# A norm weight moved into w_out's rows, the gate as one product, the scaled state per head, in a new order of work

### What is the reference?

```python
h = _rms_norm(x, norm_g)
proj = jnp.einsum('bld,de->ble', h, w_in)
q, f, i, z_a, u, v, z_b = jnp.split(proj, splits, axis=-1)
qf = jax.nn.silu(q).reshape(B, L, H_A, DK)
forget = lbr + (1.0 - lbr) * jax.nn.sigmoid(f).reshape(B, L, H_A, DK)
logf = jnp.log(forget)
k = 1.0 - forget
# S_t = diag(f_t) S_(t-1) + k_t v_t^T ;  o_t = S_t^T q_t
o_a, s_new = _hgrn2_chunked(qf, logf, k, i.reshape(B, L, H_A, DV), s0)
o_a = _rms_norm(o_a, hgrn_norm_g.reshape(H_A, DV)).reshape(B, L, D_A)
o_a = o_a * jax.nn.silu(z_a)
u = jax.nn.gelu(u)
v_n = _layer_norm(jax.nn.gelu(v), sgu_ln_g, sgu_ln_b)
sgu = u * _chunk_spatial_mix(v_n, w_s, b_s)
o_b = sgu * jax.nn.silu(z_b)
out = x + jnp.einsum('ble,ed->bld', jnp.concatenate([o_a, o_b], -1), w_out)
y = _rms_norm(out, final_norm_g)
```

### What was edited?

- The heads' norm weight (ghn) is multiplied into the first four blocks of rows of w_out when they are cast; the other four are multiplied by 1.0.
- The gate (mixA) becomes one product of the transposed heads with silu(z_a), over 512 columns, in place of four with ghn as a second factor.
- The scaled state (spb) is written by four multiplications with a column, one per head, in place of one product with a broadcast operand.
- All five engines' lists of steps get a new order.

```diff
@@ -490,18 +490,18 @@
             def I(i):
                 rows(G_I, i, t_I, v_I)
 
-            xT(0), xT(1), xT(SI), F(0, 0), F(0, 1), FS(), Q(0, 0), QS(), prepare(), ZA(0, 0), Q(0, 1), ZA(0, 1), ZAS(), ZBS(), ZB(0, 0), ZB(0, 1)
-            US(), U(0, 0), scores_sample(), U(0, 1), V(0), V(1), V(SI), I(0), xT(2), scores(0), I(1), I(SI), xT(3), F(1, 0), F(1, 1), scores(1)
-            o_u(0), state(1, 0), ZA(1, 0), mix(0), Q(1, 0), Q(1, 1), state(1, 1), onT(0), o_u(1), mix(1), ZA(1, 1), ZB(1, 0), out(0, 0), out(0, 1)
-            ZB(1, 1), onT(1), state(1, 2), xT(4), U(1, 0), U(1, 1), state(1, 3), out(1, 0), V(2), out(1, 1), V(3), xT(5), I(2), I(3)
+            xT(0), xT(1), xT(SI), F(0, 0), F(0, 1), FS(), QS(), Q(0, 0), Q(0, 1), prepare(), ZA(0, 0), ZAS(), ZA(0, 1), ZB(0, 0), ZB(0, 1), ZBS()
+            U(0, 0), US(), U(0, 1), V(0), scores_sample(), V(1), V(SI), I(0), xT(2), scores(0), I(1), I(SI), xT(3), F(1, 0), F(1, 1), scores(1)
+            state(1, 0), o_u(0), ZA(1, 0), Q(1, 0), mix(0), Q(1, 1), state(1, 1), onT(0), o_u(1), ZA(1, 1), ZB(1, 0), mix(1), out(0, 0), out(0, 1)
+            ZB(1, 1), onT(1), state(1, 2), U(1, 0), xT(4), U(1, 1), state(1, 3), out(1, 0), V(2), out(1, 1), V(3), xT(5), I(2), I(3)
             for r in range(2, NR - 1):
                 (a, b), (c, d), (n0, n1), s = TILES[r - 1], TILES[r], following(r), SI if r == SQ else None
                 o_turn(r), mix(s), F(r, 0), scores(a), F(r, 1), scores(b), o_u(a), state(r, 0), ZA(r, 0), onT(s), Q(r, 0), out(s, 0), out(s, 1)
-                Q(r, 1), mix(a), state(r, 1), onT(a), o_u(b), ZA(r, 1), ZB(r, 0), mix(b), out(a, 0), out(a, 1), ZB(r, 1), state(r, 2), onT(b)
-                U(r, 0), xT(n0), U(r, 1), state(r, 3), out(b, 0), V(c), V(d), out(b, 1), I(c), xT(n1), I(d)
-            scores(12), F(7, 0), F(7, 1), scores(13), o_u(12), Q(7, 0), Q(7, 1), ZA(7, 0), mix(12), o_u(13), onT(12), ZA(7, 1), ZB(7, 0), mix(13)
-            out(12, 0), ZB(7, 1), out(12, 1), U(7, 0), onT(13), U(7, 1), out(13, 0), V(14), V(15), out(13, 1), I(14), I(15), scores(14), scores(15)
-            o_u(14), mix(14), onT(14), mix(15), o_u(15), out(14, 0), out(14, 1), onT(15), out(15, 0), out(15, 1)
+                Q(r, 1), onT(a), mix(a), state(r, 1), o_u(b), ZA(r, 1), mix(b), ZB(r, 0), out(a, 0), out(a, 1), ZB(r, 1), state(r, 2), U(r, 0)
+                xT(n0), onT(b), U(r, 1), V(c), out(b, 0), state(r, 3), V(d), out(b, 1), I(c), xT(n1), I(d)
+            scores(12), F(7, 0), F(7, 1), scores(13), o_u(12), Q(7, 0), mix(12), ZA(7, 0), Q(7, 1), onT(12), o_u(13), ZB(7, 0), ZA(7, 1), mix(13)
+            ZB(7, 1), out(12, 0), out(12, 1), onT(13), U(7, 0), U(7, 1), V(14), out(13, 0), V(15), out(13, 1), I(14), I(15), scores(14), scores(15)
+            o_u(14), mix(14), onT(14), o_u(15), mix(15), out(14, 0), out(14, 1), onT(15), out(15, 0), out(15, 1)
@@ -517,7 +517,9 @@
                         e.activation(w_in_sb[:, c, 512 * g:512 * g + 512], wst[k % NSLOT], AF.Copy, scale=ngc[:, c:c + 1]).then_inc(a_cast, 1)
                     else:
                         hf = gi - 7
-                        e.activation(w_out_sb[:, c, 512 * hf:512 * hf + 512], wst[k % NSLOT], AF.Copy).then_inc(a_cast, 1)
+                        w.wait_ge(d_par, 16)
+                        gain = ghn[:, c:c + 1] if c < 4 else 1.0
+                        e.activation(w_out_sb[:, c, 512 * hf:512 * hf + 512], wst[k % NSLOT], AF.Copy, scale=gain).then_inc(a_cast, 1)
 
             def xsq(i):
                 if i is None:
@@ -696,20 +698,20 @@
...
             for r in range(2, NR - 1):
                 z, (a, b), (c, d) = TILES[r - 2][1], TILES[r - 1], TILES[r]
                 (n0, n1), s = following(r), SI if r == SQ else None
-                osq(s), fsq(z), F(r, 0), fsc(z), s0c(r, 0), s0c(r, 1), F(r, 1), osq(a), oq(r, 0), ln(r), ZA(r, 0), fsq(s), Q(r, 0), Q(r, 1)
-                s0c(r, 2), fsc(s), xsq(n0), oq(r, 1), osq(b), s0c(r, 3), ZB(r, 0), ZA(r, 1), exps(r), ZB(r, 1), oq(r, 2), fsq(a), U(r, 0), U(r, 1)
-                fsc(a), oq(r, 3), xsq(n1), gvv(c), gvv(d), vh(c), vh(d)
-            fsq(11), fsc(11), F(7, 0), F(7, 1), osq(12), ln(7), Q(7, 0), osq(13), Q(7, 1), ZA(7, 0), ZA(7, 1), ZB(7, 0), exps(7), ZB(7, 1), U(7, 0)
-            fsq(12), U(7, 1), fsc(12), gvv(14), gvv(15), vh(14), vh(15), fsq(13), osq(14), fsc(13), osq(15), fsq(14), fsc(14), fsq(15), fsc(15)
+                osq(s), fsq(z), F(r, 0), s0c(r, 0), fsc(z), s0c(r, 1), F(r, 1), osq(a), oq(r, 0), ln(r), ZA(r, 0), Q(r, 0), s0c(r, 2), xsq(n0)
+                fsq(s), Q(r, 1), osq(b), fsc(s), oq(r, 1), s0c(r, 3), ZA(r, 1), ZB(r, 0), exps(r), ZB(r, 1), oq(r, 2), fsq(a), U(r, 0), U(r, 1)
+                fsc(a), gvv(c), oq(r, 3), xsq(n1), gvv(d), vh(c), vh(d)
+            fsq(11), fsc(11), F(7, 0), F(7, 1), osq(12), ln(7), Q(7, 0), osq(13), Q(7, 1), ZA(7, 0), ZA(7, 1), ZB(7, 0), exps(7), ZB(7, 1), fsq(12)
+            U(7, 0), U(7, 1), fsc(12), gvv(14), gvv(15), vh(14), vh(15), fsq(13), osq(14), fsc(13), osq(15), fsq(14), fsc(14), fsq(15), fsc(15)
@@ -742,7 +744,9 @@
                         e.tensor_scalar(w_in_sb[:, c, 512 * g:512 * g + 512], wst[k % NSLOT], ngc[:, c:c + 1], None, ALU.mult).then_inc(v_cast, 1)
                     else:
                         hf = gi - 7
-                        e.tensor_copy(w_out_sb[:, c, 512 * hf:512 * hf + 512], wst[k % NSLOT]).then_inc(v_cast, 1)
+                        w.wait_ge(d_par, 16)
+                        gain = ghn[:, c:c + 1] if c < 4 else 1.0
+                        e.tensor_scalar(w_out_sb[:, c, 512 * hf:512 * hf + 512], wst[k % NSLOT], gain, None, ALU.mult).then_inc(v_cast, 1)
 
             def xT(i):
                 if i is None:
@@ -869,8 +873,9 @@
                 w.wait_ge(v_S, i)
                 if i >= 2:
                     w.wait_ge(t_o, i - 1)
-                e.tensor_tensor(Spb[i % 2][:].rearrange("k (h v) -> k h v", h=4), Sst[:].rearrange("k (h v) -> k h v", h=4),
-                                ercol[r % 2][:, :, j:j + 1].to_broadcast([128, 4, 128]), ALU.mult).then_inc(v_Spb, 1)
+                for h in range(4):
+                    op = e.tensor_scalar(Spb[i % 2][:, hs(h)], Sst[:, hs(h)], ercol[r % 2][:, h, j:j + 1], None, ALU.mult)
+                op.then_inc(v_Spb, 1)
 
             def upd(i):
                 r, j = i // 2, i % 2
@@ -940,10 +945,8 @@
                     w.wait_ge(v_cast, NCAST)
                 else:
                     w.wait_ge(a_fsq, y - 1)
-                for h in range(4):
-                    z = szaS[:, h, :] if i == SI else sza[i // 2 % 2][:, h, 128 * (i % 2):128 * (i % 2) + 128]
-                    op = e.scalar_tensor_tensor(mixT[y % 2][:, h, :], onT_ps[:, hs(h)], ghn[:, h:h + 1], z, ALU.mult, ALU.mult)
-                op.then_inc(v_mixA, 1)
+                z = szaS[:] if i == SI else sza[i // 2 % 2][:, :, 128 * (i % 2):128 * (i % 2) + 128]
+                e.tensor_tensor(mixT[y % 2][:, 0:4, :], onT_ps.rearrange("v (h t) -> v h t", h=4), z, ALU.mult).then_inc(v_mixA, 1)
 
             def add(i, hf):
                 if i is None:
@@ -963,23 +966,23 @@
...
             for r in range(2, NR - 1):
                 z, (a, b), (c, d) = TILES[r - 2][1], TILES[r - 1], TILES[r]
                 (n0, n1), s = following(r), SI if r == SQ else None
-                t1f(s), rs(s), spb(a), rf(z), sc(a), khm(r, 0), onn(s), khm(r, 1), sc(b), kks(r), mixA(s), rs(a), upd(a), add(s, 0), onn(a)
-                add(s, 1), snew(r, 0), spb(b), rf(s), t1f(a), mixA(a), snew(r, 1), khm(r, 2), scan(r), rs(b), E(r), onn(b), add(a, 0), t1f(b)
-                add(a, 1), snew(r, 2), mixA(b), xT(n0), rf(a), khm(r, 3), snew(r, 3), add(b, 0), upd(b), bn(c), bn(d), vr(c), add(b, 1), xT(n1)
-                I(c), vr(d), I(d)
-            rf(11), sc(12), spb(12), sc(13), kks(7), rs(12), upd(12), onn(12), spb(13), t1f(12), mixA(12), scan(7), t1f(13), E(7), add(12, 0)
-            rs(13), add(12, 1), onn(13), mixA(13), upd(13), rf(12), add(13, 0), bn(14), bn(15), vr(14), add(13, 1), vr(15), I(14), vout(15), sc(14)
-            spb(14), I(15), sc(15), rf(13), upd(14), rs(14), t1f(14), onn(14), spb(15), mixA(14), upd(15), rs(15), t1f(15), add(14, 0), onn(15)
-            add(14, 1), mixA(15), rf(14), add(15, 0), add(15, 1), rf(15)
+                spb(a), t1f(s), rs(s), rf(z), sc(a), khm(r, 0), khm(r, 1), onn(s), sc(b), kks(r), mixA(s), rs(a), upd(a), add(s, 0), onn(a)
+                snew(r, 0), spb(b), add(s, 1), rf(s), t1f(a), mixA(a), snew(r, 1), khm(r, 2), scan(r), rs(b), E(r), add(a, 0), onn(b), t1f(b)
+                add(a, 1), snew(r, 2), mixA(b), khm(r, 3), xT(n0), rf(a), upd(b), bn(c), add(b, 0), snew(r, 3), add(b, 1), bn(d), I(c), xT(n1)
+                vr(c), vr(d), I(d)
+            rf(11), sc(12), spb(12), sc(13), kks(7), rs(12), upd(12), onn(12), spb(13), t1f(12), mixA(12), scan(7), rs(13), t1f(13), E(7)
```

(39 more changed lines are left out.)

### Where does the old version spend its time?

One profiled execution on the slowest core, in us unless ns is written; L12 is line 12 of the kernel. 1 busy time (PEld: TensorE's weight loads), 2 busy tenths in 40 slices (PEclk: granted clock), 3 DMA queues, 4 the chain that ended last, 5 costly groups with the idle time before them and its releaser, 6 DMA issues.

```text
span 408.0 us, 9013 instructions; the slowest of 8 cores (401.8 to 408.0 us)
## 1 busy us (share of the span) xinstructions
PE 337.6 (83%) x2800; PEld 240.8 (59%) x2824; DVE 261.8 (64%) x631; ACT 268.1 (66%) x524; POOL 210.0 (51%) x183
## 2 busy tenths in 40 slices
PE   0189978488989889988999899999999999986580
PEld 0177865156765767576747674777568748753430
DVE  0348313577856787678767865879478857847850
ACT  2449686747881889279937794587749857684222
POOL 2220070433558148823882378518974893574454
PEclk9998789798999999999999899999999999999586
DMA  7999999964451644514352424301350320130322
GB/s 196 313 247 318 277 239 275 278 214 138 133 164 63 203 145 125 194 65 118 118 168 117 116 93 135 151 0 55 103 208 2 105 104 2 51 106 2 129 78 103
DMA packets 36913, 57.61 MB, mean 141 GB/s; under 512 B 2946, under 2 KB 20226, under 8 KB 36868
## 3 DMA queue, kind: packets, MB, share of 16 engines
q1 hardware_dynamic: 36868, 57.05, 45.1%
HBM read 43.15 MB, written 13.89 MB: 140 GB/s over the span
## 4 chain that ended last, share of the span: by engine, by line
PE 44%; DVE 16%; ACT 13%; issue 13%; DMA 6%; POOL 5%; SPq 1%; POOLq 1%; DVEq 1%; ACTq 0%
PE bank L308 18%; PE bank L453 9%; PE bank L330 9%; DVE bb L781 3%; DMA sza<-w_in 2%; DVE vrs L825 2%; ACT mixT L680 2%; DVE mixT L945 1%; DMA mixT<-w_out 1%; DVE xres L955 1%; SPq L1126 1%; DVE t L929 1%; POOL rso L1076 1%; DVE stat L812 1%; ACT Tt L544 1%
## 5 line engine op out<-in xcount | busy, mean ns | idle before, releaser
L308 PE MATMUL bank<-hT,w_in_sb 128*128 128x256 bf16 x1280 | 155.7, 280 | 4.6 <-DVE hT L760 1.2
L308 PEld LDWEIGHTS bank<-hT,w_in_sb 128*128 128x128 bf16 x1280 | 126.7, 101 | 25.7 <-issue 6.2
L330 PE MATMUL bank<-w_in_sb,hT 128*128 128x512 bf16 x264 | 63.5, 386 | 8.2 <-DVE w_in_sb L742 5.2
L453 PE MATMUL bank<-w_out_sb,mixT 128*128 128x512 bf16 x256 | 60.6, 385 | 4.9 <-DVE mixT L945 1.8
L1076 POOL TENSOR_TENSOR rso<-rso,mhalf 128x4 f32<-128x4 f32 x17 | 20.8, 1225 | 64.6 <-DVE rso L909 64.6
L330 PEld LDWEIGHTS bank<-w_in_sb,hT 128*128 128x128 bf16 x272 | 26.3, 99 | 40.0 <-issue 11.4
L1091 POOL TENSOR_TENSOR xres<-xres,gf_bc 128x1024 f32<-128x1024 f32 x17 | 45.9, 2702 | 4.7 <-ACT xres L687 4.7
L453 PEld LDWEIGHTS bank<-w_out_sb,mixT 128*128 128x128 bf16 x272 | 26.3, 99 | 33.1 <-issue 5.7
L635 ACT ACTIVATE vhat<-gv,vrs 128x512 bf16<-128x512 f32 x16 | 13.0, 812 | 34.5 <-DVE vrs L825 34.5
L955 DVE TENSOR_TENSOR xres<-bank,xres 128x512 f32<-128x512 f32 x34 | 23.3, 686 | 13.7 <-PE bank L453 13.5
L1110 POOL TENSOR_TENSOR mixT<-t,gu 128x512 bf16<-128x512 bf16 x16 | 18.7, 1168 | 23.7 <-DVE t L929 23.5
(11 more groups left out here) (156 smaller groups left out, 670.0 us busy)
## 6 DMA issues: line engine op xcount, KB each, us to landing
xin<-xp SPq DMA_DIRECT2D x16, 512.0 KB, 6.8
xres<-xp SPq DMA_DIRECT2D x16, 512.0 KB, 4.7
yp<-xres SPq DMA_DIRECT2D x16, 512.0 KB, 3.1
xres<-w_in SPq DMA_DIRECT2D x20, 256.0 KB, 9.1
s0buf<-s SPq DMA_DIRECT2D x16, 256.0 KB, 3.6
ss_o<-s0buf SPq DMA_DIRECT2D x16, 256.0 KB, 3.3
mixT<-w_in SPq DMA_DIRECT2D x8, 256.0 KB, 9.9
s0buf<-w_in SPq DMA_DIRECT2D x5, 256.0 KB, 11.2
```

What stands on the lines that cost most here:

```text
L308: mm = e.matmul(banks[bk][:, bl * 256:(bl + 1) * 256], w_in_sb[:, c, col:col + 128], hT[r % 2][:, c, :], start=(c == 0), stop=(c == 7))
L330: mm = e.matmul(banks[bk][:], src[:, c, :], w_in_sb[:, c, 512 * g:512 * g + 512], start=(c == 0), stop=(c == 7))
L453: mm = e.matmul(banks[bk][:], mixT[yo(i) % 2][:, c, :], w_out_sb[:, c, 512 * hf:512 * hf + 512], start=(c == 0), stop=(c == 7))
```

### How long did it take before?

| What | Value |
|---|---|
| time, median of 3 runs | 409.42 us (409.14 to 409.58) |
| the profiled execution: its own time | 410.8 us |
| its span, slowest core (all cores 401.8 to 408.0) | 408.0 us |
| TensorE busy (PE) | 337.6 us, 83% |
| VectorE (DVE) | 261.8 us, 64% |
| ScalarE (ACT) | 268.1 us, 66% |
| GpSimd (POOL) | 210.0 us, 51% |
| chain that ended last, by engine | PE 44%, DVE 16%, ACT 13%, issue 13%, DMA 6%, POOL 5% |

### What was predicted before the run?

TensorE was taken to pace the steady part, weight transfers the start, a serial chain of the last two tiles the end. Gains of 0.9 and 0.4 (1.3 us) plus 0.6 for reordering gave 407.5 us, range 403.5 to 411.5.

### Did it help?

Run time went up by 0.75%.

| | before | changed |
|---|---|---|
| time, median | 409.42 us (409.14 to 409.58) | 413.25 us over all runs; over the four kept 412.8 us (411.04 to 413.25) |
| ratio | 1 | 1.0075, 95% interval 1.0048 to 1.0102 |
| span of the slowest core, profiled run | 408.0 us | 410.3 us |
| median of the cores' spans, die 0 / die 1 | 405.8 / 405.3 us | 406.1 / 404.9 us |
| VectorE busy, slowest core | 261.8 us | 262.6 us |

The change made the kernel slower by 0.75%.

What follows compares the result with a forecast made beforehand.

Steps and rivals of the forecast that it cites:

- As four pieces it should take 1.1 us, if what stretched it spares them.: Last scaled state on VectorE, at the end: four pieces reading one tile and a column take 1.1 us, not 2.45.
- a gain of 0.9 us at the end: Last tiles: with a shorter last state, GpSimd's product ending at 386.42 bounds the start of the product at 387.33.
- the sign of the forecast: Whole kernel: faster by over 0.2% with chance 0.56, within 0.2% with 0.19, slower with 0.25.
- the condition: Last scaled state: whatever stretched the one product to 2.45 us spares the four pieces, so they take 1.1 us.
- A gate saves 0.43 us.: Gate on VectorE, per tile: four products, about 1.12 us, become one priced like the residual add, 0.69 us.
- VectorE wins about 4 us.: VectorE's busy time: 17 x 0.43 less 16 x 0.19, about 4 us of 262, off the path while TensorE is fed.
- For the reordering a further 0.6 us.: All engines' lists: an allowance of 0.6 us gain that no row fixes, since TensorE has idle time left.
- The way to the other side that was named,: Seven rounds: TensorE waits some 0.5 us each for a bank or gate, 3.5 less 1.3: 411.6 us; slower: chance 0.25.

### Why was the prediction wrong?

The main cause is the scaled state, written per head. On VectorE its four multiplications stand still while a GpSimd product runs, and the last one lies on the chain that sets the end. There the four pieces took 3.52 us, against 2.44 us for the one product of before. With the state alone put back as one product, the kernel took 409.32 us (one run), and the cores' spans fell by 2.0 +- 0.4 us to a mean of 403.4 us, 1.0 +- 0.4 below the kernel before; 1.2 of the 2.0 us lie in the stretch that ends with the last state, and where the rest lies was not found. With the state left per head, and one GpSimd product moved out of its way by two places in a list, the spans fell to 403.3 us, and the last state took 1.59 us. That move shows that the time went into waiting for GpSimd. It does not compare the two forms, since the one product of before waits 1.76 us at the same place.

- **"As four pieces it should take 1.1 us, if what stretched it spares them."** From this the prediction took a gain of 0.9 us at the end. This is the step that failed: the sign of the forecast hung on it. The pieces are cheaper than thought when nothing disturbs them, 0.86 us for four (the one product then takes 0.68). But what stretched the one product stretches them too, and more than once. The first piece waited 1.7 us for the end of one GpSimd product, the third about 1 us for the next, which started between two pieces. A single product waits once. The trace of before already held the reason. These are VectorE and GpSimd of the kernel before around 301 us:

```profile
301.50 2.10 DVE L872 TENSOR_TENSOR Spb<-Sst,ercol 128x512 bf16<-128x512 f32 x1
```

```profile
300.92 2.13 POOL L1096 TENSOR_TENSOR gu<-gu,szb 128x1024 bf16<-128x1024 bf16 x1
```

  GpSimd ends at 303.05, VectorE 0.55 us later, near the 0.68 us that this product takes alone. The same trace showed that a form with one tensor and a column waits as well. Such a cast of w_in, 0.48 to 0.49 us as a rule, took 0.92 us on that core and ended 0.28 us behind a GpSimd product; on another core one took 2.33 us:

```profile
59.56 0.92 DVE L742 TENSOR_SCALAR w_in_sb<-Qt,par_sb 128x512 bf16<-128x512 f32 x1 [7.66 <-DMA Qt<-w_in]
```

```profile
58.06 2.14 POOL L1029 TENSOR_TENSOR Kt<-kk,bb 128x1024 bf16<-128x1024 bf16 x1
```

  So that trace spoke against the condition. The changed kernel shows the wait again in the state and in KhTm (the masked sample keys, also one tensor and a column), whose mean rose from 353 to 593 ns without an edit to it. The Trainium skill's page "SBUF — State Buffer", section "Who interferes with whom", states it: a multiplication by a scalar can run in a mode that takes both of VectorE's ports, the second pair is shared with GpSimd, and the one that comes second "fully blocks". The traces here agree, with 1.97 us for a piece that otherwise takes 0.27.

- **"A gate saves 0.43 us."** The direction was right and the size too small. It was priced by the residual add, 0.69 us, which reads float32. Between 16-bit tensors the one product takes 0.42 us, so a gate saves 1.12 - 0.42 = 0.70 us. The row to price it by was the copy of the transposed keys, 128x512 in 16 bits out of a bank, at 416 ns in the kernel before. Gate and casts alone, in the old order, gave 408.71 us, a ratio of 0.9973 (0.9951 to 0.9996), and 1.2 us a core. The page "VectorE: DVE Perf Modes" of the Trainium skill has both answers: its tier table gives a product with an operand in PSUM the single rate, its section "Why PSUM operands drop a tier" up to the double rate, and the single one for float32. The 0.42 us against 0.69 us sides with the section.

- **"VectorE wins about 4 us."** It won nothing, 262.6 us against 261.8. The gate gave back 11.2 us (17.9 to 6.7, over the 16 prompt tiles), and the state took 7.3 more, about half of it by the order: in the new order alone the one product takes 18.4 us where it took 14.6, because it meets a GpSimd product in six of its sixteen runs and not in three. The rest went mostly into two other steps: KhTm from 5.4 to 9.2 us, the subtraction that writes E from 9.8 to 13.2. The new order alone lengthens KhTm as much (a mean of 592 ns) and hardly touches E; the gate alone in the old order lengthens E (1.84 us each, from 1.23).

- **"For the reordering a further 0.6 us."** The new order alone measured 404.2 +- 0.3 us a core against 404.4 +- 0.2: nothing that can be told from zero. In the mean core of the changed kernel the start (up to round 1) and rounds 2 to 4 gained 4.1 us and round 1 and rounds 5 and 6 lost 2.7.

- **The way to the other side that was named,** TensorE waiting half a microsecond in each round for 411.6 us, came near the time by another road. Only round 1 went its way: it became 2.1 us longer, and TensorE's longest wait there rose from 1.9 to 3.2 us on core 1. Rounds 2 to 4 became 2.3 us shorter, and the loss that the runs could trace to an edit sits at the end.

What stays open is the larger part of the size. The mean core of the changed kernel is 405.4 us, 1.0 above before, but the time is that of the slowest core: over four runs the slowest core of the changed kernel averaged 409.6 us, and that of the kernel before 407.0 us over 16 later runs. Beside those the changed kernel's one run, 410.63 us, was only 0.3% above before. In the profiled run the slowest core lost 4.4 us in round 2 to a state that ScalarE awaited from HBM for 4.1 us, and to TensorE's clock at half for 3.4 us after a wait of 2.5 us. None of the other 15 profiled cores of the changed kernel waited more than 2.2 us for such a state after the start, and none of the kernel before more than 2.0. Whether the change makes such a late core likelier was not settled.

### What carries over to other kernels?

Before an instruction of VectorE is replaced by another form, look at what GpSimd runs beside it, and compare the longest of that instruction with its median; here a maximum of 2.44 us over a median of 0.68 was a wait, and the new form shared it. Whether it will can be read from other instructions of the new form in the same trace. Cutting one operation into pieces gives GpSimd a chance to come in between each two of them, so a piece count is also a count of possible waits. Here the pieces met GpSimd in six of sixteen states, and a second GpSimd product came in between in one, the last. Where such a wait lies on the path to the end, moving GpSimd's work by a place or two can be worth more than another form: here 1.9 us at the last state.

### What did the runs show of the hardware?

A multiplication of one tensor in SBUF (the memory beside the engines) by a column waits for GpSimd just as a product of two tensors does: 128 columns took 0.27 us alone, and 1.97 us when it started 0.24 us after a GpSimd product of 2.12 us. GpSimd took its turn between VectorE's pieces: its next product started 0.2 us after the last one, at the very time at which the third piece started, and that piece then took 1.24 us. GpSimd can be the one that waits: its product into mixT, 1.15 us as a rule, took 3.21 us for two tiles of the changed kernel, where it started just after VectorE's scan of 2.28 us and ended 0.94 us behind it. And a product of a 16-bit bank with a 16-bit tensor, 512 columns, took 0.42 us, against 0.69 us for float32.
